# Decayed pair products of a 128-token chunk formed in 64x64 parts

## What was changed

Below the top level no pair joins a token of the first 64 with one of the last 64. The seven products of those levels (32 to 1, and the token with itself) are now each done as two 64x64 products, one for each half of the chunk, on partitions 0 to 63 and 64 to 127 of the same 64 columns of PSUM. Mask and sum run over 7x64 = 448 columns. The top level, one half's keys against the other half's queries, is a 64x64 product of its own beside the transposed keys; it needs no mask, leaves PSUM with them (192 columns in one copy of ScalarE), and is multiplied by the values after the rest. The chunk's output is therefore built up half by half. The new state moves to another bank of PSUM. A semaphore `within_ps` holds the last multiplication until those of the halves are done.

```diff
@@ decay_tables
     sums, picks = (np.stack(a, 1).astype(np.float32) for a in (sums, picks))
     both = lambda a: np.stack([a, a[::-1, :, ::-1]])
-    return both(sums), both(picks)
+
+    within = both(picks)[:, :, 1:, :]
+    return both(sums), np.concatenate([within[:, :HALF, :, :HALF], within[:, HALF:, :, HALF:]], 1)
@@ buffers
-        picks_sb = front0("picks_sb", [2, 8, P])
+        picks_sb = front0("picks_sb", [2, NWITHIN, HALF])
-        picked = front0("picked", [8, P])
+        picked = front0("picked", [NWITHIN, HALF])
-        pairs_sb = front0("pairs_sb", [2, P])
-        kend = front0("kend", [2, P])
+        pairs_sb = front0("pairs_sb", [2, HALF])
+        kend = front0("kend", [2, P + HALF])
@@ VectorE
-                    dve.tensor_tensor(picked[:, :, :], ps[:, 4:6, :].rearrange("p a (b t) -> p (a b) t", t=P),
+                    dve.tensor_tensor(picked[:, :, :],
+                                      ps[:, 4, 0:NWITHIN * HALF].rearrange("p (l t) -> p l t", t=HALF),
                                       picks_sb[:, i // NT, :, :], ALU.mult).then_inc(pairs_left, 1)
...
-                    dve.tensor_copy(state[:, :], ps[:, 7, P:2 * P]).then_inc(chunk_s, 1)
+                    dve.tensor_copy(state[:, :], ps[:, 5, 0:P]).then_inc(chunk_s, 1)
@@ ScalarE
-                    act.activation(kend[:, i % 2, :], ps[:, 6, 0:P], ACT.Copy).then_inc(kend_left, 1)
+                    act.activation(kend[:, i % 2, :], ps[:, 6, 0:P + HALF], ACT.Copy).then_inc(kend_left, 1)
@@ TensorE
+            halves = [(slice(0, HALF), slice(HALF, P)), (slice(HALF, P), slice(0, HALF))]
 
             def head(h, ahead):
                 def parts(s, which=slice(None)):
 
                 def chunk(i):
                     d, c = i // NT, chunk_of(i)
-                    pe.wait_ge(pairs_left, h * 2 * STEPS + 2 * i + 2)
-                    pe.wait_ge(kend_left, h * STEPS + i + 1)
-                    if i == 0:
-                        pe.wait_ge(att_o, h * NT + NT)
-                        pe.wait_ge(taken, h * 3 + 2)
-                    else:
-                        pe.wait_ge(chunk_o, h * STEPS + i)
-                    if i and s_before(i):
-                        pe.wait_ge(chunk_s, h * 6 + s_before(i))
+                    free = [(att_o, h * NT + NT), (taken, h * 3 + 2)] if i == 0 else [(chunk_o, h * STEPS + i)]
+                    kept = [(chunk_s, h * 6 + s_before(i))] if i and s_before(i) else []
+                    wait_apart(pe, prep, 12, (pairs_left, h * 2 * STEPS + 2 * i + 2), (kend_left, h * STEPS + i + 1),
+                               *free, *kept)
+                    near, far = halves[d]
+                    for rows in (near, far):
+                        ins = pe.matmul(ps[rows, 7, 0:P], pairs_sb[rows, i % 2, :], hi_now[rows, c, :], start=True,
+                                        stop=i % NT == 0 and rows == near)
+                    ins.then_inc(within_ps, 1)
                     if i % NT:
-                        pe.matmul(ps[:, 7, 0:P], qe[:, i % 3, 0, :], state[:, :], start=True, stop=False)
-                    ins = pe.matmul(ps[:, 7, 0:P], pairs_sb[:, i % 2, :], hi_now[:, c, :], start=i % NT == 0, stop=True)
+                        for rows in (near, far):
+                            pe.matmul(ps[rows, 7, 0:P], qe[:, i % 3, 0, rows], state[:, :], start=False, stop=rows == near)
                     if i not in LAST:
-                        ins = pe.matmul(ps[:, 7, P:2 * P], kend[:, i % 2, :], hi_now[:, c, :], start=True, stop=True)
+                        pe.matmul(ps[:, 5, 0:P], kend[:, i % 2, 0:P], hi_now[:, c, :], start=True, stop=True)
+                    wait_apart(pe, prep, 12, (within_ps, h * STEPS + i + 1))
+                    ins = pe.matmul(ps[far, 7, 0:P], kend[near, i % 2, P:P + HALF], hi_now[near, c, :], start=False, stop=True)
                     ins.then_inc(chunk_ps, 1)
@@ TensorE, the loop over the steps
-                    for n in range(8):
+                    for n in range(1, 8):
                         left = ke[:, i % 2, n, :] if n < 6 else kT
                         right = qe[:, i % 3, n + 1, :] if n < 7 else qT
-                        to = ps[:, 4 + n // 4, (n % 4) * P:(n % 4 + 1) * P]
-                        ins = pe.matmul(to, left, right, start=True, stop=True)
+                        for half in halves[0]:
+                            ins = pe.matmul(ps[half, 4, (n - 1) * HALF:n * HALF], left[:, half], right[:, half],
+                                            start=True, stop=True)
                     ins.then_inc(pairs_ps, 1)
                     if i == 0:
                         pe.wait_ge(att_o, h * NT + NT)
                     else:
                         pe.wait_ge(kend_left, h * STEPS + i)
+                    near, far = halves[d]
+                    pe.matmul(ps[near, 6, P:P + HALF], ke[:, i % 2, 0, near], qe[:, i % 3, 1, far], start=True, stop=True)
                     pe.transpose(ps[:, 6, 0:P], ke[:, i % 2, 6, :], ident).then_inc(kend_ps, 1)
                     if i:
                         chunk(i - 1)
```

More of the change, by code:

```diff
@@ L57 @@
 LEVELS = (64, 32, 16, 8, 4, 2)
+HALF = P // 2
+NWITHIN = len(LEVELS) + 1
 NOPAIR = 1 << 20
@@ L356, in encoder_block @@
         kend_left = sem("kend_left")
+        within_ps = sem("within_ps")
         chunk_ps = sem("chunk_ps")
@@ L509, in _ @@
                 sp.dma_start(part_x(j), x_tiles[:, j, :]).then_inc(x_again, 16)
-            HALF = NK // 2 * F
+            HALF_W = NK // 2 * F
             def load_gate(q, e, half):
                 tensor, at = gate_at[q]
-                sp.dma_start(tensor[:, at + half * HALF:at + (half + 1) * HALF],
-                             w_gate[e][:, half * HALF:(half + 1) * HALF]).then_inc(gate_in[q], 16)
+                sp.dma_start(tensor[:, at + half * HALF_W:at + (half + 1) * HALF_W],
+                             w_gate[e][:, half * HALF_W:(half + 1) * HALF_W]).then_inc(gate_in[q], 16)
             def load_up(q, e, half):
                 tensor, at = up_at[q]
-                sp.dma_start(tensor[:, at + half * HALF:at + (half + 1) * HALF],
-                             w_up[e][:, half * HALF:(half + 1) * HALF]).then_inc(up_in[q], 16)
+                sp.dma_start(tensor[:, at + half * HALF_W:at + (half + 1) * HALF_W],
+                             w_up[e][:, half * HALF_W:(half + 1) * HALF_W]).then_inc(up_in[q], 16)
             def load_in(q, e, half):
@@ L527, in load_down @@
                 tensor, at = down_at[q]
-                sp.dma_start(tensor[:, at:at + 2 * HALF], w_down[e]).then_inc(down_in[q], 16)
+                sp.dma_start(tensor[:, at:at + 2 * HALF_W], w_down[e]).then_inc(down_in[q], 16)
             for half in range(2):
@@ L566, in refill_whole @@
                 for (tensor, at), rows, here in ((gate_at[q], w_gate, gate_in), (up_at[q], w_up, up_in)):
-                    sp.dma_start(tensor[:, at:at + 2 * HALF], rows[e]).then_inc(here[q], 16)
+                    sp.dma_start(tensor[:, at:at + 2 * HALF_W], rows[e]).then_inc(here[q], 16)
                 sp.wait_ge(down_done, done)
@@ L908, in leave_chunk @@
                     dve.wait_ge(chunk_s, h * 6 + s_before(i))
-                    dve.scalar_tensor_tensor(state[:, :], state[:, :], dec[:, i:i + 1], ps[:, 7, P:2 * P],
+                    dve.scalar_tensor_tensor(state[:, :], state[:, :], dec[:, i:i + 1], ps[:, 5, 0:P],
                                              ALU.mult, ALU.add).then_inc(chunk_s, 1)
```

## The computation

```python
b = jnp.cumsum(gc, axis=2)                       # logs of the gates
o_inter = jnp.einsum('bhtk,bhkv->bhtv', qc * jnp.exp(b), S)
diff = b[:, :, :, None, :] - b[:, :, None, :, :]
decay = jnp.exp(jnp.where(mask[:, :, None], diff, -jnp.inf))
A = jnp.einsum('bhtk,bhsk,bhtsk->bhts', qc, kc, decay)      # pair products, s <= t
o = o_inter + jnp.einsum('bhts,bhsv->bhtv', A, vc)
S = jnp.exp(b_last)[..., None] * S + jnp.einsum('bhsk,bhsv->bhkv', kc * jnp.exp(b_last - b), vc)
```

## Where the time went without the edit

| what | value |
|---|---|
| median of three runs | 1024.5 us |
| the profiled execution's own time | 1027.48 us |
| its span in the profile | 1025.6 us |
| TensorE busy (matmuls) | 887.8 us, 87% |
| VectorE busy | 466.2 us, 45% |
| ScalarE busy | 235.8 us, 23% |
| GpSimd busy | 216.8 us, 21% |
| mask of the products (L839), 32 times | median 1224 ns each |
| sum over the levels (L842), 32 times | 61.7 us, mean 1930 ns |

### One profiled run, no edit

How to read it: one execution, slowest core, us unless ns; L and a number is a source line. 1 busy time by engine, 2 the same in 40 slices (tenths; PEclk the granted TensorE clock), 3 DMA queues, 4 the chain that set the end, 5 groups by cost and what they waited for, 6 DMA issues and landing times.

```text
span 1025.6 us, 11693 instructions
## 1 busy us (share of the span) xinstructions
PE 887.8 (87%) x3913; PEld 450.7 (44%) x3913; DVE 466.2 (45%) x675; ACT 235.8 (23%) x505; POOL 216.8 (21%) x243
## 2 busy tenths in 40 slices
PE   5998999899988996999968888988888898877783
PEld 3444566457545663576653333333333333332331
DVE  1654698569955996498681111011111111111115
ACT  4124322532253224322211111011111111110112
POOL 1012433234231433163201111110111111011015
PEclk9999999999999998999979999899999999899996
DMA  9922020203020005400889999999999999999975
GB/s 290 360 62 59 3 81 1 82 0 82 0 82 0 0 0 170 164 1 1 335 363 382 426 425 428 424 427 428 425 428 427 427 427 427 426 429 427 428 313 198
DMA packets 69729, 252.72 MB, mean 246 GB/s; under 512 B 14368, under 2 KB 47392, under 8 KB 55872
## 3 DMA queue, kind: packets, MB, share of 16 engines
q1 hardware_dynamic: 64256, 242.17, 58.8%
q0 software_dynamic: 4864, 8.01, 2.1%
q10 hardware_dynamic: 576, 2.10, 0.5%
HBM read 244.26 MB, written 16.78 MB: 255 GB/s over the span
## 4 chain that ended last, share of the span: by engine, by line
PE 57%; DVE 15%; DMA 12%; ACT 6%; issue 6%; SPq 2%; POOL 0%; DVEq 0%; ACTq 0%; POOLq 0%
PE ps L1692 18%; DMA ring<-in_w_up 11%; PE ps L1438 10%; PE ps L1715 9%; PE ps L1447 4%; PE ps L1573 4%; DVE sg L793 4%; PE ps L1531 2%; DVE hid L1139 2%; PE ps L1703 2%; DVE square L813 2%; DVE picked L839 1%; ACT sl L1371 1%; ACT probs L1253 1%; PE ps L1486 1%
## 5 line engine op out<-in xcount | busy, mean ns | idle before, releaser
L1438 PE MATMUL ps<-w_sb,hT 128*128 128x512 f32 x512 | 231.0, 598 | 3.8 <-DMA w_sb<-in_w_in 3.0
L1692 PE MATMUL ps<-ring,xT 128*64 128x512 f32 x704 | 155.2, 593 | 8.9 <-DMA ring<-in_w_up 7.6
L1438 PEld LDWEIGHTS ps<-w_sb,hT 128*128 128x128 f32 x512 | 95.6, 191 | 116.3 <-issue 106.4
L1139 DVE SCALAR_TENSOR_TENSOR hid<-ps,wslot,sl 64x512 f32<-64x512 f32 x33 | 25.0, 756 | 224.8 <-ACT sl L1371 224.7
L704 POOL DMA_INDIRECT pair_rows<-ysb,idx_s x32 | 29.4, 919 | 387.7 <-DVE ysb L1148 387.7
L1692 PEld LDWEIGHTS ps<-ring,xT 128*64 128x64 f32 x704 | 54.6, 137 | 106.6 <-issue 105.2
L660 POOL TENSOR_TENSOR ke<-decay,turned 128x896 f32<-128x896 f32 x32 | 69.4, 2169 | 150.6 <-ACT decay L1275 150.5
L1715 PE MATMUL ps<-ring,hidT 128*64 128x512 f32 x352 | 85.2, 627 | 11.9 <-ACT hidT L1375 11.9
L1148 DVE COPY ysb<-ps 64x512 f32<-64x512 f32 x32 | 22.2, 692 | 157.9 <-PE ps L1715 157.9
L1692 PE MATMUL ps<-extra_gate,xT 128*64 128x512 f32 x176 | 77.4, 592 | 4.0 <-DMA extra_rest<-in_w_up 4.0
L1692 PE MATMUL ps<-extra_rest,xT 128*64 128x512 f32 x176 | 77.5, 593 | 0.0
(11 more groups left out here) (228 smaller groups left out, 1109.8 us busy)
## 6 DMA issues: line engine op xcount, KB each, us to landing
ring<-in_w_down SPq DMA_DIRECT2D x22, 2048.0 KB, 27.5
ring<-in_w_gate SPq DMA_DIRECT2D x18, 2048.0 KB, 26.1
ring<-in_w_up SPq DMA_DIRECT2D x18, 2048.0 KB, 31.0
extra_rest<-in_w_down SPq DMA_DIRECT2D x10, 2048.0 KB, 25.8
w_sb<-in_w_in SPq DMA_DIRECT2D x64, 256.0 KB, 4.6
extra_gate<-in_w_gate SPq DMA_DIRECT2D x8, 2048.0 KB, 24.7
extra_rest<-in_w_up SPq DMA_DIRECT2D x8, 2048.0 KB, 29.3
ring<-in_w_gate SPq DMA_DIRECT2D x8, 1024.0 KB, 9.5
```

The lines of the kernel that those rows point to most:

```text
L1139: dve.scalar_tensor_tensor(hid[p][CAP:P, :], ps[CAP:P, 2 + p, :], wslot[CAP:P, p, :], sl[p][CAP:P, :], ALU.mult, ALU.mult).then_inc(hid_do ...
L1438: ins = pe.matmul(ps[:, j % 2, :], hT[:, k, j * P:(j + 1) * P], w_sb[:, (2 * k + n) * 512:(2 * k + n + 1) * 512], start=k == 0, stop=k == ...
L1692: ins = pe.matmul(ps[n * CAP:(n + 1) * CAP, 2 + p, :], xT[:, k, p * CAP:(p + 1) * CAP], tensor[:, at + k * F:at + (k + 1) * F], start=k == ...
```

## Timing with the edit

Run time stayed within half a per cent, up by 0.37%.

The changed kernel takes 1027.82 us (median of ten runs) beside 1024.48 us for the kernel before on the same chips. The ratio is 1.0037, with a 95% interval of 1.0028 to 1.0046: about 3.8 us slower by the ratio and 3.3 us by the medians, where 1010 us was forecast. One of the ten runs took 1547.3 us at a granted clock of 0.56 and is left out of the ratio. The profiled execution took 1030.56 us, with a span of 1028.6 us.

What follows compares the result with a forecast made beforehand. TensorE was taken to set the pace of the recurrence steps, VectorE nearly as loaded. VectorE's relief (9 us) and TensorE's shorter step (6 us) together take 15 us off 1024.5: forecast 1010 us, range 995 to 1030 us.

Steps and rivals of the forecast that it cites:

- TensorE sets the pace of the recurrence steps: In four heads of eight steps, TensorE bounds the time, with VectorE nearly as loaded.
- The product term: Pair products on TensorE: 28 instructions of 64 columns cost about 1.6 us one after another, 0.8 us fully side by side.
- The step that failed: TensorE's step around the products: added product 0.11 us, second chunk multiplication 0.22 us, mostly covered wait; step taken as -0.2 us.
- the forecast's two terms: Over the recurrence: VectorE's relief gives 9 us in all, TensorE's shorter step 6 us over 32 steps.
- The covered wait: In TensorE's step, the added wait is mostly covered by other products.
- The relief of VectorE: Mask and sum over 448 of 1024 columns give back TensorE's idle time, 2.2 us a head, 9 us in all.
- The way to the other side: On TensorE, each 64-column instruction costs its full 0.11 us: 58 us more, less 9, about 1073 us; chance of slower 0.20.

## Review

### Why the prediction was wrong

The main cause: the change makes TensorE switch between tile shapes (128x128, 128x64, 64x64) seven times in a middle step of the recurrence, where all its products had the full shape, and a switch costs about 0.15 us. With the chunk part (the products with values and state, from the transposed keys to the next sums) in the full shape again, the same wait and one late product still in it, that part fell from 1.77 to 0.98 us a step and the kernel took 1011.4 us against 1027.8 us: 1.3% faster than the kernel before in place of 0.4% slower. (That kernel puts the kept keys in the place of the pair products, so it is a measurement of time and not a kernel to use.) With nothing but the state product in two halves, which adds two switches, the kernel before went from 1025.5 to 1029.4 us and its chunk part from 0.70 to 1.04 us.

Point by point:

- That TensorE sets the pace of the recurrence steps was right for the changed kernel, and all but right for the kernel before: there it also waited 1.9 us for VectorE in each of the first three heads. Its middle step went from 6.92 to 7.39 us. The three heads' recurrence grew by only 0.2 us each, as these waits went at the same time; the last head's, which had none, grew by 2.9 us.
- The product term, 28 instructions of 64 columns in 0.8 us with the halves side by side or 1.6 us one after another, was right at its lower end: from their start to the start of the next group they took 0.86 us (0.97 us to the end of the last). The first step of a head, which has no chunk part and only the two switches around the products, became 0.57 us shorter, 5.70 us in place of 6.27.
- The step that failed is what was put around them. The forecast priced the remainder as one product (0.11 us), one more multiplication (0.22 us) and a covered wait, and took -0.2 us a step, at most +0.15. The instructions cost what was said, but the switches between their shapes were in no term: five in the chunk part (0.79 us), one ahead of the products (0.09 us: projection to products went from 3.43 to 3.52 us) and one between the top-level product and the transposed keys (0.16 us: with the chunk part in the full shape, 0.38 us lie between the starts of the top-level product and of the first product of the chunk part, where the two in between take 0.11 us each without a switch). Together 1.04 us. With the products 0.92 us shorter and 0.33 us for the two added ones this gives +0.45 us; the step measured +0.47 us. Without the switches it would have been about 0.6 us shorter than before, an estimate from this sum; with five of the seven gone it took 6.59 us, 0.33 us shorter.
- In the forecast's two terms: against the kernel before with mask and sum halved in columns, in which TensorE waits for neither, TensorE's own work grew by 2.9 us in each of the first three heads and 3.1 us in the last, 11.8 us where -6 us was forecast. The relief was worth 8.4 us where 9 us were forecast. That leaves 3.4 us. At the start of the last step of routing the changed kernel is 3.25 us later than the kernel before (525.76 and 522.51 us).
- The covered wait was rightly judged. With the wait and the accumulation of the late product taken out, the kernel took 1028.5 us and its step was still 7.39 us.
- The relief of VectorE was sized well and added wrongly. Mask and sum fell to 0.62 and 0.93 us. In the kernel before, with TensorE's work kept as it was, halving the columns of mask and sum brings 8.4 us over the four recurrences; 9 us were forecast. That the size came out is in part luck: the wait of a head's last chunk, 1.2 us, was taken as coming on top of the 1.4 us for the state, of which it is a part, and the last head, counted like the others, gave back only 0.3 us. And TensorE's waits for VectorE disappear as well when TensorE itself is slower: with mask and sum done twice in the changed kernel, as long as before the change, it took 1027.3 us, the same. So in the changed kernel the relief was worth nothing of its own. The forecast let it stand as a term whatever became of TensorE's step.
- The way to the other side was sought in the wrong place, in a fixed price of each small instruction. A small instruction next to its like is cheap: 28 of them took 0.86 us, 0.03 us each. It is dear next to one of another shape, and so is a full one: the product for the new state, the same two full-shape instructions throughout, takes 0.42 us between groups of other shapes and 0.22 us among full ones.

The Trainium skill, "TensorEngine Tiling (Array Packing)", section "Key Properties", says that a change of the tiling mode, as against a change of the tile within a mode, drains the engine. That such a change costs time agrees with the traces, 0.14 to 0.17 us for each one in the chunk part; what the engine does in this time they don't show.

The weight loads show how a switch looks. This is from the loads in the timeline of the kernel before, at the end of a projection and the start of the products:

```profile
146.53 0.19 PEld L1573 LDWEIGHTS ps<-qe,ke 128*128 128x128 f32 x1 [0.24 <-issue]
146.96 1.31 PEld L1573 LDWEIGHTS ps<-qe,ke 128*128 128x128 f32 x11 [0.24 <-issue]
```

and of the changed kernel:

```profile
148.22 0.66 PEld L1583 LDWEIGHTS ps<-qe,ke 128*64 128x64 f32 x20 [0.76 <-issue]
```

Before, the first weights of the products were loaded 0.43 us ahead, during the last projection matmul. After, the first load begins at 148.22, at the start of its own matmul. How much of a switch is this late load no run here separates.

### What to carry to other kernels

When a product is cut into parts of the array, count the changes of tile shape in the order of the instructions, not only the columns: here seven changes at about 0.15 us, 1.04 us, outweighed the 0.8 us that the products saved with the top-level one counted in. Group products of one shape, and leave small ones in the full shape where they stand between full ones, as the state product does here (full again in the changed kernel, it brought 0.23%). And do not add the relief of a second engine to the sum as long as it is open whether the first engine's own step grows: both fill the same waits.

### What was not expected of the hardware

VectorE won much less than its two operations gave. These groups of the whole run are of the kernel before (busy us, mean ns | idle before):

```profile
L660 POOL TENSOR_TENSOR ke<-decay,turned 128x896 f32<-128x896 f32 x32 | 69.4, 2169 | 150.6 <-ACT decay L1275 150.5
...
L883 DVE TENSOR_TENSOR qe<-decay,turned 128x896 f32<-128x896 f32 x32 | 60.3, 1884 | 0.0
...
L886 DVE SCALAR_TENSOR_TENSOR qe<-turned 128x128 f32<-128x128 f32 x32 | 14.6, 456 | 0.0
```

and these of the changed kernel:

```profile
L665 POOL TENSOR_TENSOR ke<-decay,turned 128x896 f32<-128x896 f32 x32 | 80.3, 2510 | 154.7 <-ACT decay L1281 154.7
...
L889 DVE TENSOR_TENSOR qe<-decay,turned 128x896 f32<-128x896 f32 x32 | 66.7, 2084 | 15.2 <-ACT decay L1281 15.1
L892 DVE SCALAR_TENSOR_TENSOR qe<-turned 128x128 f32<-128x128 f32 x32 | 37.3, 1166 | 0.0
```

Mask and sum shrank by 51.3 us (100.8 to 49.5), but the same decayed queries took 29.1 us more (74.9 to 104.0), and GpSimd's decayed keys 10.9 us more. VectorE now waits for the exponentials (15.1 us) and so starts on them in the same moment as GpSimd in many of the steps (16 of the 32 show this wait). Where both start together, as in the fourth step of the first head, the keys take 2.98 us in place of 2.08, and the small operation that follows on VectorE 2.17 us in place of 0.28. The Trainium skill, "SBUF — State Buffer", section "SBUF: two separate sides", says that a VectorE operation with two SBUF inputs and a GpSimd operation that reads SBUF lock each other out for a whole instruction; these durations agree with operations that wait for one another. None of it reached TensorE's products here, whose only wait in the first head's recurrence (114 to 182 us) was 0.2 us for an exponential.
